# A block triangular inverse rewritten on 64-row diagonal blocks, two side by side in 64 columns

## What was changed

The inverse is carried to b = 32 on the 64-row diagonal blocks alone. The two blocks of a 128-row tile are stored side by side: rows 0 to 63 and rows 64 to 127, both in columns 0 to 63, so that every operand of DVE and ACT has 4 x 64 columns in place of 4 x 128. The function `corners` issues a 64x64 product for each head and each of the two diagonal quarters of the array, which doubles the number of products. The transposes (`t2`) become products with an identity of 64 columns. The off-diagonal quarter of the matrix is kept in `ATx` and used only by level 64, where X and Z are one 64x64 product for each head on one quarter; Y at level 32 is made for the upper block alone. DVE makes `AT` and `ATx` in three passes in place of one and joins the inverse into the full-width `TTf`, whose lower left quarter it clears. GpSimd makes six half masks in eight small copies, and the result of `ks1` goes to a buffer of its own.

The diff:

```diff
--- before.py
+++ after.py
@@ -150,15 +150,19 @@
 
         ATg = flat(ring, MIX * 2048, (3, HEADS, 128))
         W0 = (MIX + 1) * 2048
-        AT = flat(ring, W0, (3, HEADS, 128))
+        AT = flat(ring, W0, (3, HEADS, 64))
+        ATx = flat(ring, W0 + 768, (2, HEADS, 64))
         attnT = flat(ring, W0 + 1536, (3, HEADS, 128))
         kbqg = flat(ring, W0 + 3072, (2, HEADS, TOK))
         W1 = W0 + 3072 + 2560
         cat = flat(ring, W1, (QT, CATN))
-        T_ = flat(ring, W1, (3, HEADS, 128))
-        TT = flat(ring, W1 + 1536, (3, HEADS, 128))
-        X1 = flat(ring, W1 + 3072, (3, HEADS, 128))
-        LT = flat(ring, W1 + 4608, (3, HEADS, 128))
+
+        T_ = flat(ring, W1, (3, HEADS, 64))
+        TTf = flat(ring, W1 + 1536, (2, HEADS, 128))
+        X1 = flat(ring, W1 + 3072, (3, HEADS, 64))
+        TT = flat(ring, W1 + 3840, (3, HEADS, 64))
+        LT = flat(ring, W1 + 4608, (3, HEADS, 64))
+        v1_rows = flat(ring, W1 + 5120, (HEADS, 128))
         assert W1 + 6144 + 512 <= 12 * 2048
         L0 = 12 * 2048
         Sg = flat(ring, L0, (BATCHES * HEADS, 128))
@@ -259,6 +263,8 @@
         lvm_lo = flat(ring, W1 + 6144, (4, 128))
 
         lvm = [lvm_lo[:, i, :] for i in range(4)] + [lvm_hi[:, i, :] for i in range(3)]
+
+        half_lvm = [lvm_lo[:, i, 0:64] for i in range(4)] + [lvm_lo[:, i, 64:128] for i in range(2)]
         masks = sb("masks", [128, 256 + TOK])
         tri8, tri16, rst = flat(masks, 0, (128,)), flat(masks, 128, (128,)), flat(masks, 256, (TOK,))
         b8 = sb("b8", [64, 64])
@@ -321,7 +327,7 @@
         ab_exp, ab_mid, g_ready = sem("ab_exp"), sem("ab_mid"), sem("g_ready")
         gneg_ready, dt_exp, kdf_ready, kb_ready = sem("gneg_ready"), sem("dt_exp"), sem("kdf_ready"), sem("kb_ready")
         dt_ready = sem("dt_ready")
-        lt_ready, t2t_ready, inv_ready = sem("lt_ready"), sem("t2t_ready"), sem("inv_ready")
+        lt_ready, t2t_ready, masks_ready = sem("lt_ready"), sem("t2t_ready"), sem("half_masks_ready")
         rt_ready, vm_ready = sem("rt_ready"), sem("vm_ready")
         osq_ready, onr_ready, gn_ready, o_ready = sem("osq_ready"), sem("onr_ready"), sem("gn_ready"), sem("o_ready")
         la_act, la_ready, lev_sub, lev_exp, lev_ready = (sem(n) for n in (
@@ -551,6 +557,10 @@
             for g in range(2, 4):
                 step(pool.tensor_tensor(sel4[:, :], sel4[:, :], ident[:, 32 * g:32 * g + 24], ALU.add))
             step(pool.memset(ab[:, :, :], 0.0), consts)
+            for i in range(6):
+                if i >= 4:
+                    step(pool.tensor_copy(half_lvm[i][0:64, :], lvm[i][0:64, 0:64]))
+                step(pool.tensor_copy(half_lvm[i][64:128, :], lvm[i][64:128, 64:128]), masks_ready if i == 5 else None)
 
             full(pool, "xT01")
             step(pool.memset(sel[0:64, :, :], 0.0))
@@ -888,40 +898,47 @@
                 done(pe.matmul(o[:, 0:TOK], ones[:, :], gsq[:, h, :], start=True, stop=True), f"om{h}")
             out_gate(3)
 
+            def corners(o, lhs, rhs, parts):
+
+                for h in range(HEADS):
+                    for z in parts:
+                        u = slice(z, z + 64)
+                        mm = pe.matmul(o[u, h, :], lhs[u, h, :], rhs[u, h, :], start=True, stop=True)
+                return mm
+
             for s in range(3):
-                n = TILE_N[s]
                 pe.wait_ge(t2t_ready, s + 1)
-                o = p3(take(f"t2{s}"), HEADS, 128)
-                for h in range(HEADS):
-                    mm = pe.transpose(o[0:n, h, 0:n], TT[0:n, s, h, 0:n], ident[0:n, 0:n])
-                done(mm, f"t2{s}")
+                o = p3(take(f"t2{s}"), HEADS, 64)
+                unit = mid(pairs[:, 0:64], HEADS)
+                done(corners(o, TT[:, s], unit, (0, 64) if s < 2 else (0,)), f"t2{s}")
             products("Q")
             lts = 0
             for b in LEVELS[1:]:
                 tiles = [s for s in range(3) if b in levels_of(s)]
                 for s in tiles:
-                    n = TILE_N[s]
-                    lts += 1
-                    pe.wait_ge(lt_ready, lts)
-                    if b == 2:
-                        freed(pe, f"t2{s}")
+                    freed(pe, f"t2{s}" if b == 2 else f"Y{s}{b // 2}")
+                    o = p3(take(f"X{s}{b}"), HEADS, 64)
+                    if b < 64:
+                        lts += 1
+                        pe.wait_ge(lt_ready, lts)
+                        mm = corners(o, LT[:, s], T_[:, s], (0, 64) if s < 2 else (0,))
                     else:
-                        freed(pe, f"Z{s}{b // 2}")
-                    o = p3(take(f"X{s}{b}"), HEADS, 128)
-                    for h in range(HEADS):
-                        mm = pe.matmul(o[0:n, h, 0:n], LT[0:n, s, h, 0:n], T_[0:n, s, h, 0:n], start=True, stop=True)
+                        for h in range(HEADS):
+                            mm = pe.matmul(o[64:128, h, :], ATx[0:64, s, h, :], T_[0:64, s, h, :], start=True, stop=True)
                     done(mm, f"X{s}{b}")
                 for s in tiles:
-                    n = TILE_N[s]
+                    if b > 2:
+                        freed(pe, f"Z{s}{b // 2}")
                     freed(pe, f"X{s}{b}")
                     if b != levels_of(s)[-1]:
-                        o = p3(take(f"Y{s}{b}"), HEADS, 128)
+                        o = p3(take(f"Y{s}{b}"), HEADS, 64)
+                        done(corners(o, TT[:, s], X1[:, s], (0, 64) if s < 2 and b < 32 else (0,)), f"Y{s}{b}")
+                    o = p3(take(f"Z{s}{b}"), HEADS, 64)
+                    if b < 64:
+                        mm = corners(o, X1[:, s], TT[:, s], (0, 64) if s < 2 else (0,))
+                    else:
                         for h in range(HEADS):
-                            mm = pe.matmul(o[0:n, h, 0:n], TT[0:n, s, h, 0:n], X1[0:n, s, h, 0:n], start=True, stop=True)
-                        done(mm, f"Y{s}{b}")
-                    o = p3(take(f"Z{s}{b}"), HEADS, 128)
-                    for h in range(HEADS):
-                        mm = pe.matmul(o[0:n, h, 0:n], X1[0:n, s, h, 0:n], TT[0:n, s, h, 0:n], start=True, stop=True)
+                            mm = pe.matmul(o[0:64, h, :], X1[64:128, s, h, :], TTf[64:128, s, h, 64:128], start=True, stop=True)
                     done(mm, f"Z{s}{b}")
 
             def gate(nm, m):
@@ -948,7 +965,8 @@
                 freed(pe, f"Z{s}{levels_of(s)[-1]}")
                 o = p3(take(f"v{s}"), HEADS, 128)
                 for h in range(HEADS):
-                    mm = pe.matmul(o[0:n, h, :], TT[0:n, s, h, 0:n], R[0:n, s, h, :], start=True, stop=True)
+                    lhs = TTf[:, s, h, :] if s < 2 else TT[0:64, s, h, :]
+                    mm = pe.matmul(o[0:n, h, :], lhs, R[0:n, s, h, :], start=True, stop=True)
                 done(mm, f"v{s}")
 
             def gdn_out(s):
@@ -996,7 +1014,7 @@
             rhs_rows(2, qkv[:, 8:12, :], PROMPT)
             gate("gb", 1)
             freed(pe, "ks1")
-            rhs_rows(1, LT[:, 1, :, :], 0)
+            rhs_rows(1, v1_rows, 0)
             new_values(2)
             gate("ga", 2)
             new_values(1)
@@ -1474,13 +1492,15 @@
 
             for s in range(3):
                 n = TILE_N[s]
-                evac(f"t2{s}", T_[0:n, s, :, 0:n], n, n)
+                o = p3(full(act, f"t2{s}"), HEADS, 64)
+                free(nc.scalar.copy(T_[0:n, s, :, :], o[0:n, :, :]), f"t2{s}")
             silu_gate(3)
             for b in LEVELS[1:]:
                 for s in range(3):
                     if b in levels_of(s):
-                        n = TILE_N[s]
-                        evac(f"X{s}{b}", X1[0:n, s, :, 0:n], n, n)
+                        u = slice(0, TILE_N[s]) if b < 64 else slice(64, 128)
+                        o = p3(full(act, f"X{s}{b}"), HEADS, 64)
+                        free(nc.scalar.copy(X1[u, s, :, :], o[u, :, :]), f"X{s}{b}")
             def sigmoid_gate(nm, m):
                 o = full(act, f"{nm}{m}")
                 free(A((gate_a if nm == "ga" else gate_b)[m % 4], o[:, 0:TOK], ACT.Sigmoid), f"{nm}{m}")
@@ -1822,7 +1842,7 @@
 
             def level(s, i, signal=None):
                 n = TILE_N[s]
-                step(TTo(LT[0:n, s, :, 0:n], AT[0:n, s, :, 0:n], mid(lvm[i][0:n, 0:n], HEADS), ALU.mult), signal)
+                step(TTo(LT[0:n, s, :, :], AT[0:n, s, :, :], mid(half_lvm[i][0:n, :], HEADS), ALU.mult), signal)
 
 
             dve.wait_ge(silu_done, QT)
@@ -1830,28 +1850,43 @@
             for s in range(3):
                 n = TILE_N[s]
                 o = p3(full(dve, f"A{s}"), HEADS, 128)
-                free(TTo(AT[0:n, s, :, 0:n], o[0:n, :, 0:n], attnT[0:n, s, :, 0:n], ALU.mult), f"A{s}")
+                if s == 0:
+                    dve.wait_ge(masks_ready, 1)
+                if s < 2:
+                    step(TTo(AT[64:128, s, :, :], o[64:128, :, 64:128], attnT[64:128, s, :, 64:128], ALU.mult))
```

(30 more changed lines are left out.)

## What the kernel has to compute

```python
SEQ = 256; DEC_BATCH = 8; DEC_SEQ = 8; H_A = 4; DK_A = DV_A = 128; GDN_CHUNK = 64

def _gated_delta_rule(q, k, v, g, beta, s0):
    ...
    lower = jnp.where(strict, jnp.einsum('bnhid,bnhjd->bnhij', kb, kc) * decay, 0.0)
    amat = lower + jnp.eye(c, dtype=lower.dtype)
    rhs = jnp.concatenate([vb, kb * jnp.exp(gc)[..., None]], axis=-1)
    sol = lax.linalg.triangular_solve(amat, rhs, left_side=True, lower=True, unit_diagonal=True)
    u, w = sol[..., :DV_A], sol[..., DV_A:]
    ...
    # per chunk: v_new = u - w s;  o = qg s + attn v_new;  s = s * glast + kd^T v_new
```

## The kernel as it stood

| What | Value |
|---|---|
| measured time, median (range) | 1331.93 us (1330.14 to 1332.4) |
| span of the profiled execution | 1330.0 us |
| PE busy | 1274.0 us (96%) in 6358 instructions |
| DVE, ACT, POOL busy | 434.8 us (33%), 256.1 us (19%), 32.9 us (2%) |
| chain that ended last, by engine | PE 73%, DMA 23%, ACT, DVE and issue 1% each |
| HBM traffic over the span | 442.30 MB read, 5.02 MB written, 336 GB/s |
| 180 to 200 us: PE, DVE, ACT busy | 19.61, 13.99, 4.34 us of 20; granted clock 1.00; 1 GB/s |
| 200 to 220 us: PE, DVE, ACT busy | 19.23, 11.19, 4.07 us of 20; granted clock 1.00; 2 GB/s |

### One profiled run, no edit

The page is one execution under the profiler, slowest core; times in us unless marked ns, Lnnn a source line. Parts: engine busy times, 40 slices in busy tenths (PEclk is TensorE's granted clock), DMA queues, the critical chain, the costliest instruction groups (busy, mean ns, idle before and its releaser), DMA issues.

```text
span 1330.0 us, 16413 instructions
## 1 busy us (share of the span) xinstructions
PE 1274.0 (96%) x6358; PEld 640.7 (48%) x6358; DVE 434.8 (33%) x813; ACT 256.1 (19%) x479; POOL 32.9 (2%) x76
## 2 busy tenths in 40 slices
PE   7999999999999999999999999999999999999997
PEld 6767687667563443434434344343424334343433
DVE  3546665571144231222312222132122223222223
ACT  3464442210130111101101110111101011111102
POOL 6000000000000000000000000000000000000000
PEclk9999999999999999999999999999999999999999
DMA  9632310339668999999999999999999999999994
GB/s 274 191 95 69 95 33 1 91 115 348 251 254 343 414 428 427 428 427 428 429 427 429 429 427 430 428 429 429 428 429 429 427 429 429 428 429 428 428 428 186
DMA packets 62034, 447.84 MB, mean 337 GB/s; under 512 B 7653, under 2 KB 30265, under 8 KB 37292
## 3 DMA queue, kind: packets, MB, share of 16 engines
q1 hardware_dynamic: 59980, 440.34, 80.6%
q0 software_dynamic: 2016, 6.99, 1.8%
HBM read 442.30 MB, written 5.02 MB: 336 GB/s over the span
## 4 chain that ended last, share of the span: by engine, by line
PE 73%; DMA 23%; ACT 1%; DVE 1%; issue 1%; SPq 0%; DVEq 0%; ACTq 0%
PE bank L689 35%; DMA ring<-in_w_gate_up_dram 23%; PE bank L627 15%; PE bank L1123 7%; PE bank L1198 2%; PE bank L1054 2%; PE bank L1223 2%; PE bank L703 1%; PE bank L912 1%; PE bank L924 1%; PE bank L920 1%; PE bank L642 1%; PE bank L1191 1%; PE bank L744 0%; PE bank L857 0%
## 5 line engine op out<-in xcount | busy, mean ns | idle before, releaser
L689 PE MATMUL bank<-ring,zgb 128*64 128x512 f32 x2560 | 574.0, 596 | 23.3 <-DMA ring<-in_w_gate_up_dram 22.3
L689 PEld LDWEIGHTS bank<-ring,zgb 128*64 128x64 f32 x2560 | 176.7, 137 | 386.7 <-issue 325.8
L2032 DVE TENSOR_TENSOR xbuf<-xbuf,bank 128x512 f32<-128x512 f32 x85 | 58.5, 688 | 377.6 <-PE bank L1198 305.3
L627 PE MATMUL bank<-hTb,ring 128*128 128x320 f32 x640 | 179.0, 437 | 1.3 <-DVE hTb L1653 0.8
L627 PEld LDWEIGHTS bank<-hTb,ring 128*128 128x128 f32 x640 | 121.1, 191 | 54.9 <-issue 7.4
L689 PE MATMUL bank<-ring,oABb 128*64 128x512 f32 x512 | 112.6, 592 | 0.0
L1583 ACT COPY zgb<-bank 128x512 f32<-128x512 f32 x32 | 18.8, 586 | 485.4 <-PE bank L689 485.4
L2061 DVE COPY zgb<-bank 128x512 f32<-128x512 f32 x32 | 22.1, 691 | 232.9 <-PE bank L689 232.7
L1123 PEld LDWEIGHTS bank<-oABb,h2b 128*128 128x128 f32 (+1 forms) x768 | 88.7, 196 | 13.0 <-issue 13.0
L1123 PE MATMUL bank<-oABb,h2b 128*128 128x128 f32 (+1 forms) x768 | 94.1, 284 | 0.0
L1593 ACT COPY hTb<-bank 64x512 f32<-64x512 f32 x64 | 37.1, 580 | 193.7 <-PE bank L689 192.7
(11 more groups left out here) (391 smaller groups left out, 839.4 us busy)
## 6 DMA issues: line engine op xcount, KB each, us to landing
ring<-in_w_gate_up_dram SPq DMA_DIRECT2D x128, 2048.0 KB, 30.7
ring<-in_w_down_dram SPq DMA_DIRECT2D x63, 2048.0 KB, 34.0
ring<-in_w_in_dram SPq DMA_DIRECT2D x22, 1024.0 KB, 6.1
ring<-in_w_o_dram SPq DMA_DIRECT2D x4, 1024.0 KB, 14.4
ring<-in_w_up_b_dram SPq DMA_DIRECT2D x2, 1024.0 KB, 4.9
ring<-in_w_up_a_dram SPq DMA_DIRECT2D x2, 1024.0 KB, 5.1
out_dram<-ring POOLq DMA_DIRECT2D x1, 2048.0 KB, 11.4
ring<-in_w_down_dram SPq DMA_DIRECT2D x2, 1024.0 KB, 5.8
```

The lines of the kernel that those rows point to most:

```text
L627: mm = pe.matmul(o[0:m, 0:TOK], w[:, k, c0:c0 + m], rhs[:, k, :], start=(k == 0), stop=(k == kk - 1))
L689: mm = pe.matmul(o[64 * f:64 * f + 64, 0:width], lhs, w[f] if isinstance(w, list) else w[:, width * f:width * f + width], start=start, sto ...
L2032: link(TTo(v, v, bank[b][:, :], ALU.add), acc_done, n * 5 + i)
```

## On the chip

The edit saved 1.2% of the run time.

The changed kernel takes 1316.87 us (median of 4 runs, 1314.51 to 1318.08) against 1332.16 us for the kernel before in the same session (1330.14 to 1333.28). The ratio is 0.9884, with a 95% interval of 0.9869 to 0.9898: 15.3 us less. The profiled execution spans 1312.8 us, against 1330.0 before.

The account below looks back on a forecast made before the run. TensorE was taken to set the pace of the rewritten stretch: 4.2+3.8+3x3.6+2.7 = 21.5 us against 36.2, identity products 0.2 more, so 14.5 us less, all passed on: 1317.5 us, range 1312.5 to 1328.

Parts of the forecast that it names:

- TensorE set the pace of the old stretch.: From the first level's product to the gate product, 36.6 us, TensorE sets the pace; one level on two tiles takes 5.98 us.
- The quarters run at once, at a pace set by issue, 35 ns a record, 0.56 us a group.: In the levels, products on two diagonal quarters overlap and go at issue pace, 35 ns each; 16 take 0.56 us.
- A level takes 3.6 us.: Estimated length of a level on two tiles, from TensorE's 3.4 us and VectorE's 3.2; first two 4.2 and 3.8, last 2.7.
- term for VectorE, 3.2 us: VectorE's work in one level: six passes of 0.44 us and one of 0.5.
- The sum of 21.5 us: All levels of the rewritten stretch, 4.2+3.8+3x3.6+2.7 us, against 36.2 us without the 0.4 us before the gate.
- The identity products cost 0.2 us more than the transposes.: Identity products that replace the transposes on TensorE add 0.2 us.
- All of it passes on to the end.: The whole 14.5 us lies on the path to the end: TensorE stays busy behind the stage, weight loads wait for it.
- Without the overlap a level would take 6.1 us and the gain would be about 2 us.: If the quarters do not overlap, a group takes 1.02 us, a level 6.1 us, and the gain is about 2 us.
- The 64 ns that the forecast took for a lone quarter: Time of one 64x64 matmul with 64 columns on one quarter alone, from (185.13-184.62)/8.
- The way to the other side: quarters in sequence, and gaps that bring the granted clock down.: Stage and first gates behind it take some 8 us more, kernel 1340 us; chance of slower 0.04.

## Review

### Why the prediction was right

**The main cause.** The two diagonal quarters of TensorE's array (rows and columns 0 to 63, rows and columns 64 to 127) work at the same time. This let the stretch from the first level's product to the first gate behind the last level fall from 36.6 to 20.8 us. A 64x64 float32 product shows as two records; on one quarter records follow every 58 ns, on two quarters in alternation every 29 ns. A level-product of one prompt tile and its four heads, 16 records, takes 0.47 us, where eight records of the full array at 112 ns took 0.89. With the same records put on one quarter (the lower blocks left out), the kernel took 1329.3 us against 1316.9: of the gain of 15.3 us, about 12 hang on the overlap.

**The second condition.** VectorE's passes had to become shorter as well. With the overlap kept and an extra 0.29 us pass put before 30 of them, so that each pair costs 0.78 us where one wide pass took 0.72, the kernel took 1324.1 us: 8.9 us of the gain gone. With the quarters in blocks of eight records as well, which alone makes the products slower, it took 1327.6 us, no clear difference from the passes alone. The two engines work side by side, and in a level of two tiles the slower one sets the length: 5.60 us with TensorE on one quarter, 5.2 with VectorE's passes lengthened whichever the order of the quarters, 3.28 in the change.

Times are medians; the last column is from the one profiled execution of each kernel, which for the two kernels with extra passes took 1327.84 and 1327.18 us.

| Kernel | time, us | ratio to before (95%) | first level to gate, us |
|---|---|---|---|
| before | 1332.2 | 1 | 36.6 |
| the change | 1316.9 | 0.9884 (0.9869 to 0.9898) | 20.8 |
| quarters in blocks of eight | 1317.9 | 0.9896 (0.9875 to 0.9916) | 23.5 |
| 30 extra VectorE passes | 1324.1 | 0.9951 (0.9937 to 0.9966) | 30.1 |
| both of these edits | 1327.6 | 0.9963 (0.9945 to 0.9981) | 29.8 |
| all products on one quarter | 1329.3 | 0.9975 (0.9964 to 0.9986) | 32.0 |

Point by point:

- *TensorE set the pace of the old stretch.* Right. A level of 5.98 us held 5.60 us of TensorE's work and 4.62 of VectorE's, and its chain of waits lay on TensorE. With TensorE back at 5.60 us a level, all products on one quarter, most of the gain was gone.
- *The quarters run at once, at a pace set by issue, 35 ns a record, 0.56 us a group.* The overlap was right, the number and its reason were not. The 35 ns came from small products on two column halves, 32 records drawn over 1.12 us; less the 0.22 us that the last one lasts they go at (1.12-0.22)/31 = 29 ns. That is the pace here too, half of one quarter's 58 ns, and a group of 16 records takes 0.47 us. Issue can go faster: among those 32 records, pairs start 6 to 7 ns apart. Six groups make 2.8 us, below VectorE's 3.2.
- *A level takes 3.6 us.* Level 8, the first with two tiles, took 3.28 from one subtraction from `T_` to the next level's, because VectorE sets it: six passes every 0.45 to 0.46 us and one multiply of 0.5. The forecast went by TensorE's 3.4 and added 0.2 us for waits that are not there. Its term for VectorE, 3.2 us, was nearly exact, so that the pace misread for TensorE hardly counted: in this the close result owes something to luck. The sum of 21.5 us left out the 0.4 us just before the gate; with them 21.9 us were forecast and 20.8 measured, a gain of 15.9 us (36.64 - 20.78) where the forecast, less 0.2 for the identity products, had 14.5.
- *The identity products cost 0.2 us more than the transposes.* They take 1.61 us for 40 records where the transposes took 1.38 for 12, so about 0.2; the forecast holds.
- *All of it passes on to the end.* Right within what can be measured: the stretch is 15.9 us shorter, the first gate starts 16.2 us earlier, and the kernel is 15.3 us shorter. TensorE stayed busy behind the stretch (61.13 of the next 61.26 us), and the weight loads wait for its progress: the queue's longest wait for the gate products fell from 59.5 to 44.0 us, by about as much as the stretch. Nothing in the traces shows a part of the gain absorbed.
- *Without the overlap a level would take 6.1 us and the gain would be about 2 us.* With all products on one quarter a level took 5.60 us and the gain was 3.3 us (0.25% of 1332). The 64 ns that the forecast took for a lone quarter held a change of shape: of eight records that started from 184.62 us on, with the next line at 185.13, the second came 107 ns after the first, and the step inside such a run is 58 ns.
- *The way to the other side: quarters in sequence, and gaps that bring the granted clock down.* Neither happened in the stretch of the change, where the clock stayed at 1.00 and TensorE's idle times were 0.27 us at most. The second half is real, though: it showed with the extra VectorE passes (last section).

The Trainium skill, "TensorEngine Tiling (Array Packing)", section "Tiling Modes", says that different tiles of the array can load weights and multiply in parallel; the trace agrees, with 29 ns against 58. Its section "Performance Considerations" warns that after a fourfold speed-up of TensorE the copy out of PSUM may become the bottleneck. Here the speed-up of a product is twofold, and VectorE became the limit, busy for 3.03 of 3.28 us of a level; four of its seven instructions in a level read PSUM. Its section "Restrictions and Gotchas" says that different row tiles cannot access the same PSUM bank at the same time. Here both quarters write one bank, in different partitions, and the pace is still twice that of one quarter; for this layout the measurement decides.

Not tried on its own: the short last level. By the traces it went from 4.7 us (210.17 to 214.90 us before) to 3.3 (195.49 to 198.74 us after), 1.5 us of the 15.9, with some overlap at its start; so its share of the gain is read from the trace and not shown by a run.

### What to carry to other kernels

A block-diagonal product on a full array can be cut into its diagonal quarters. Here that doubled the number of matmuls and still halved their time, 0.47 us for 0.89, with consecutive ones on different rows and different columns of the array. Ask at once which engine sets the pace next: here the gain came in full only because the same layout also shortened VectorE's passes from 0.69 to 0.42 us. Measure the cost of a record inside a run of equal shapes, as the time between starts, not from its drawn length nor across a change of shape.

### What the runs showed of the hardware that was not expected

The order of the quarters mattered less than whether there were two. In blocks of eight on either quarter a record still took 40 ns, against 29 in strict alternation and 58 on one quarter.

In the run with extra passes of VectorE, TensorE's granted clock fell to half at the end of an idle time of 1.65 us, and again in the work behind one of 1.67 us that ended at 205.32 (columns as in the windows above; full speed is 2.4 GHz, half is 1.2):

```profile
187.70:189.30 1.60, 0.00 (x0) 0.00 (x0) 1.44 (x5) 0.37 (x1) 0.00 (x0) 0.97 0.00 0
189.30:192.70 3.40, 3.37 (x58) 3.37 (x59) 2.53 (x8) 0.36 (x1) 0.00 (x0) 0.51 0.02 5
192.70:194.60 1.90, 1.58 (x45) 1.44 (x41) 1.75 (x5) 0.21 (x1) 0.00 (x0) 1.00 0.01 4
197.00:205.00 8.00, 4.10 (x120) 3.55 (x114) 7.32 (x21) 1.12 (x3) 0.00 (x0) 1.00 0.01 2
205.30:208.80 3.50, 3.48 (x67) 3.48 (x68) 3.10 (x9) 0.37 (x1) 0.00 (x0) 0.64 0.00 0
```

At 0.51 it had 58 records in 3.40 us, 59 ns each, twice the 29 ns at full speed. An idle time of the same size that ended at 200.10 us, 1.66 us, was not followed by a fall there: from 197 to 205 us the clock was 1.00. So the length of one gap alone does not decide it. The change met no fall in the rewritten stretch; ahead of it, from 140 to 160 us, its mean clock was 0.92, and 0.91 in the kernel before. The time of the kernel with the extra passes went with the mean granted clock of the execution: seven executions at 0.993 to 0.996 took 1323.61 to 1324.58 us, three at 0.990 to 0.992, the profiled one among them, 1327.84 to 1329.39. How much of the 8.9 us of its median is the clock's was not separated; in the first stretch at half clock VectorE itself waited for TensorE 0.69 us in all.
